# Closing the 32-byte gaps between four large SBUF tiles, and moving one small tile

### What is the reference?

```python
x = x + 0.5 * _swiglu(_rms_norm(x, w['ffn1_norm'][i]), w['ffn1_w_in'][i], w['ffn1_w_out'][i])
h = _rms_norm(x, w['mix_norm'][i])
...  # y = gated-delta mixer (layer 0) or stick-breaking attention (layer 1) of h
x = x + y
x = x + 0.5 * _swiglu(_rms_norm(x, w['ffn2_norm'][i]), w['ffn2_w_in'][i], w['ffn2_w_out'][i])
x = x + (p[i] @ w['ple_w_in'][i]) * jax.nn.sigmoid(
    _rms_norm(x, w['ple_norm'][i]) @ w['ple_w_gate'][i])
```

### What was edited?

It takes out the three gaps of 32 bytes between hx_hi, hx_lo, hid_hi and hid_lo. The name hid0 falls away, since that place is now hx1, and all regions that began at hid0 begin there. hx_lo moves down by 32 bytes, hid_hi and what shares its place by 64, hid_lo and all that lies behind it by 96. zb_page moves out of the place of hx_hi and hx_lo to the tail of SBUF, between v_page1 and ls_page. No instruction and no semaphore is edited.

```diff
@@ -138,22 +138,18 @@
         sqb = whole.take("sqb", [P, 2, T])
         hx0 = whole.at
         hx_hi = whole.take("hx_hi", [P, KD, T], F32R)
-        whole.at += 32
         hx_lo = whole.take("hx_lo", [P, KD, T], F32R)
         hx1 = whole.at
-        whole.at += 32
-        hid0 = whole.at
         hid_hi = whole.take("hid_hi", [P, KD, T], F32R)
-        whole.at += 32
         hid_lo = whole.take("hid_lo", [P, KD, T], F32R)
         tail0 = whole.at
...
-        r = Region(hid0, room)
+        r = Region(hx1, room)
         qkv = r.take("qkv", [P, CT, T])
         gates = r.take("gates", [P, HA, T])
...
@@ -1139,13 +1135,13 @@
         att = r.take("att", [P, ZW])
         minus_tril = r.take("minus_tril", [P, P])
         minus_ones = r.take("minus_ones", [P, P])
-        zb_page = r.take("zb_page", [P, NPG, PGC])
         r = Region(scratch0, hx0)
         k_page = [r.take(f"k_page{n}", [P, D]) for n in range(NPG)]
         v_page = [r.take("v_page0", [P, D])]
         o_sum = r.take("o_sum", [P, NP, TD])
         r = Region(tail1, room)
         v_page.append(r.take("v_page1", [P, D]))
+        zb_page = r.take("zb_page", [P, NPG, PGC])
         ls_page = r.take("ls_page", [P, NPG, PGC])
```

More of the change, by code:

```diff
@@ L140, in program @@
         hx_hi = whole.take("hx_hi", [P, KD, T], F32R)
-        whole.at += 32
         hx_lo = whole.take("hx_lo", [P, KD, T], F32R)
         hx1 = whole.at
-        whole.at += 32
-        hid0 = whole.at
         hid_hi = whole.take("hid_hi", [P, KD, T], F32R)
-        whole.at += 32
         hid_lo = whole.take("hid_lo", [P, KD, T], F32R)
         tail0 = whole.at
-        r = Region(hid0, tail0)
+        r = Region(hx1, tail0)
         x_rows = r.take("x_rows", [P, NT, D])
         gain_rows = r.take("gain_rows", [10 * KD + 1, P])
-        r = Region(hid0, room)
+        r = Region(hx1, room)
         qkv = r.take("qkv", [P, CT, T])
@@ L188, in program @@
                 old_rows = r.take("old_rows", [NB * CP, QKV])
-        vT = Region(hid0, tail0).take("vT", [P, KD, T])
-        tok_out = Region(hid0 + KD * size([P, T]), tail0).take("tok_out", [P, 2, D])
+        vT = Region(hx1, tail0).take("vT", [P, KD, T])
+        tok_out = Region(hx1 + KD * size([P, T]), tail0).take("tok_out", [P, 2, D])
         r = Region(hx0, tail0)
         yT = r.take("yT", [P, KD, T])
-        r = Region(hid0, tail0)
+        r = Region(hx1, tail0)
         qT = r.take("qT", [P, KD, T])
-        pin = Region(hid0, tail0).take("pin", [P, KD, T])
+        pin = Region(hx1, tail0).take("pin", [P, KD, T])
         r = Region(small1, room)
@@ L570, in program @@
         inv_lo = r.take("inv_lo", [P, T], F32R)
-        r = Region(hid0 + 2 * HA * size([P, T]), small0)
+        r = Region(hx1 + 2 * HA * size([P, T]), small0)
         of = r.take("of", [P, 4, T])
```

### What did one profiled run look like?

How to read it: one execution, slowest core, us unless ns; L and a number is a source line. 1 busy time by engine, 2 the same in 40 slices (tenths; PEclk the granted TensorE clock), 3 DMA queues, 4 the chain that set the end, 5 groups by cost and what they waited for, 6 DMA issues and landing times.

```text
span 3091.7 us, 50936 instructions
## 1 busy us (share of the span) xinstructions
PE 2939.6 (95%) x21018; PEld 2804.5 (91%) x21018; DVE 1378.2 (45%) x1701; ACT 895.8 (29%) x1253; POOL 275.2 (9%) x307
## 2 busy tenths in 40 slices
PE   7999999998898889999999999999999999999997
PEld 6999999987887589999999999999967789999997
DVE  4434357735643354343464443434543434333355
ACT  3222234433221132221233232222344423222232
POOL 4000012202230230000010000000100000000011
PEclk9999999998897589999999999999988889999998
DMA  4222222220002213222222332322211212222221
GB/s 117 76 81 82 82 82 82 82 67 1 3 2 57 68 41 88 87 83 82 72 78 80 127 85 81 87 85 72 94 57 65 81 55 82 82 82 82 78 85 44
DMA packets 306823, 225.42 MB, mean 73 GB/s; under 512 B 8014, under 2 KB 300287, under 8 KB 306687
## 3 DMA queue, kind: packets, MB, share of 16 engines
q1 hardware_dynamic: 306674, 224.30, 24.1%
q0 software_dynamic: 64, 0.00, 0.0%
HBM read 212.14 MB, written 12.13 MB: 73 GB/s over the span
## 4 chain that ended last, share of the span: by engine, by line
PE 91%; DVE 4%; issue 1%; ACT 1%; POOL 1%; DMA 1%; another core or an unknown queue 0%; DVEq 0%; SPq 0%; POOLq 0%; ACTq 0%
PE ps L448 73%; PE ps L1005 2%; PE ps L1018 1%; PE ps L1472 1%; PE ps L1512 1%; PE ps L1015 1%; PE ps L1514 1%; PE ps L1451 1%; PE ps L1479 1%; PE ps L1085 1%; PE ps L1519 1%; PE ps L1097 1%; PE ps L1060 1%; PE ps L1441 1%; DVE w_lo L424 1%
## 5 line engine op out<-in xcount | busy, mean ns | idle before, releaser
L448 PE MATMUL ps<-hx_hi,w_hi 128*128 128x320 f32 (+1 forms) x3986 | 860.7, 297 | 13.0 <-DVE hx_lo L1585 8.5
L448 PE MATMUL ps<-hx_lo,w_hi 128*128 128x320 f32 (+1 forms) x3986 | 860.5, 296 | 0.0
L448 PE MATMUL ps<-hx_hi,w_lo 128*128 128x320 f32 (+1 forms) x3986 | 846.1, 293 | 0.0
L414 ACT ACTIVATE w_hi<-raw 128x1024 fp32r<-128x1024 f32 (+2 forms) x378 | 382.0, 1012 | 1317.4 <-PE ps L448 1300.2
L448 PEld LDWEIGHTS ps<-hx_hi,w_hi 128*128 128x128 f32 x3986 | 606.1, 188 | 15.7 <-issue 7.0
L448 PEld LDWEIGHTS ps<-hx_lo,w_hi 128*128 128x128 f32 x3986 | 617.2, 190 | 0.0
L448 PEld LDWEIGHTS ps<-hx_hi,w_lo 128*128 128x128 f32 x3986 | 610.3, 188 | 0.0
L424 DVE TENSOR_TENSOR w_lo<-raw,w_hi 128x1024 fp32r<-128x1024 f32 (+2 forms) x378 | 470.4, 1245 | 120.8 <-ACT w_hi L414 120.5
L448 PE MATMUL ps<-hid_hi,w_hi 128*128 128x320 f32 (+1 forms) x1664 | 358.5, 297 | 11.1 <-DVE of L910 8.3
L448 PE MATMUL ps<-hid_lo,w_hi 128*128 128x320 f32 (+1 forms) x1664 | 357.4, 296 | 0.0
L448 PE MATMUL ps<-hid_hi,w_lo 128*128 128x320 f32 (+1 forms) x1664 | 356.2, 295 | 0.0
(11 more groups left out here) (364 smaller groups left out, 2558.7 us busy)
## 6 DMA issues: line engine op xcount, KB each, us to landing
raw<-in_ffn_w_in SPq DMA_DIRECT2D x176, 512.0 KB, 5.0
raw<-in_ffn_w_out SPq DMA_DIRECT2D x64, 512.0 KB, 4.3
raw<-in_a_w_in SPq DMA_DIRECT2D x33, 512.0 KB, 4.1
raw<-in_ffn_w_out SPq DMA_DIRECT2D x32, 384.0 KB, 3.4
raw<-in_ple_w_gate SPq DMA_DIRECT2D x16, 512.0 KB, 4.1
raw<-in_w_kv SPq DMA_DIRECT2D x16, 512.0 KB, 4.0
k_page<-in_cache_k SPq DMA_DIRECT2D x16, 512.0 KB, 4.1
v_page<-in_cache_v SPq DMA_DIRECT2D x16, 512.0 KB, 4.4
```

Of the source, the lines that this page charges most:

```text
L414: nc.scalar.activation(w_hi[:, m, 0:k], s.view(m, slot), ACT.Copy).then_inc(w_hi_done, 1)
L448: last = nc.tensor.matmul(TILE[m][:, c0:c1], w[:, m, k], h[:, k, c0:c1], start=k == 0 and a == 0, stop=k == k_all - 1 and a == 2)
```

### What were the times without the change?

| | |
|---|---|
| time, median of 3 (range) | 3091.8 us (3089.16 to 3093.57) |
| profiled execution, its time / its span | 3093.57 us / 3091.7 us |
| TensorE matmul busy | 2939.6 us, 95% |
| TensorE weight load busy | 2804.5 us, 91% |
| VectorE busy | 1378.2 us, 45% |
| ScalarE busy | 895.8 us, 29% |
| GpSimd busy | 275.2 us, 9% |
| granted TensorE clock, mean | 0.947 of full speed |

### What was expected?

The prediction took TensorE to bound the kernel, 73% of the chain being one line's split product. With matmuls at 0 and VectorE within 0.85 us, the sum was 0 ± 0.85 us: no change, 3092 us, 8 times in 10 between 3080 and 3112.

### Faster or slower?

The edit cost 0.75% of the run time.

The kernel takes 3114.6 us (3111.27 to 3116.41) against 3090.96 us before: a ratio of 1.0075, 95% interval 1.0057 to 1.0092. It became slower by 0.75% and lies above the range that was forecast, 3080 to 3112 us. Of the profiled executions, the span grew from 3091.7 to 3117.2 us; the second one, with 3119.03 us by its time, lies a little above the four, so the two traces differ by more than the 23.6 us between the medians.

A forecast was written before the change was run, and what follows sets the result against it.

The forecast's parts named there:

- the term of the matmuls: TensorE's split-product matmuls: a pair on hx_lo and one on hx_hi both hold the engine 0.27 us, so 0.
- The term of VectorE: VectorE's writes: hid_lo takes 748 to 753 ns whichever slice, so no conflict; hx_lo's waits a tenth longer would cost 0.85 us.
- the bound of 0.85 us: TensorE's idling that hx_lo ended, 8.5 us: were those waits a tenth longer, it would cost 0.85 us.
- The rival in the prediction: Four tiles 2,048-byte multiples apart collide: 2 ns more for each of 16,950 matmuls, 34 us, about 3126 us; slower overall 0.24.

### Why was the prediction wrong?

**The main cause.** The matmuls of the split product became slower, and the gaps had been what kept them quick. How long a matmul holds TensorE depends on how the address of its moving operand stands to the address of the weights. With the gaps closed, hx_hi, hx_lo, hid_hi and hid_lo all stand a whole multiple of 256 bytes from w_hi and w_lo, and so does every matmul's first column from its weights: hx_hi lies 67,328 = 263 x 256 bytes behind w_hi, a tile has 72 x 256 bytes, a row 9 x 256, the first part of a row 5 x 256, and a block of weights 2 x 256. Six matmuls of one k step (high by high, low by high, high by low weights, each in parts of 320 and 256 columns; a six below, one turn of the loop) then take 800.0 ns on the hx tiles, at a granted clock of 1.00. With the gaps, hx_lo stood 32 bytes off, and they took 793.4 ns; hid_hi stood 64 and hid_lo 96 bytes off, and there it was 794.4 against 801.0 ns. There are 3986 / 2 = 1993 such sixes on hx and 832 on hid, so the estimate is 1993 x 6.6 + 832 x 6.6 = 18.6 us. The stages of these products grew by 17.7 us of 25.3 us between the two traces.

That it is the place relative to the weights is shown by three runs without any gap between the tiles. With all four tiles 32 bytes higher the kernel took 3078.99 us, a six 788 ns. With the two weight tiles moved by 32 bytes and all behind them by 64, zb_page in its old place, it took 3078.94 us, a six 788 ns. With weights and tiles moved together by 32 it took 3112.48 us, a six 800 ns, much as the changed kernel's 3114.6 us. A multiple of 64 bytes alone does not make it slow: with gaps of 64 and 128 bytes every tile stood a multiple of 64 bytes from the weights, and a six took 796.7 ns on hx and 794.5 ns on hid. Whether multiples of 128 make it slow was not tried.

**The step that failed** is the term of the matmuls, put at 0 in a sum of 0 ± 0.85 us; it measured 17.7 us. The prediction saw that a pair of matmuls on hx_lo, 32 bytes off, held the engine 0.27 us, as one on hx_hi did, that the mean durations were 296 and 297 ns, and took it that no matmul's speed hangs on its address. Three things were wrong with that comparison.

- The gain does not stay with the tile that is off. Before the change the pair on hx_lo held the engine 268.3 ns, longer than the 266.7 ns of after; the pair behind it, hx_hi with w_lo, held it 259.2 ns. The sum is shorter by 6.6 ns, and a comparison of hx_lo with hx_hi can't show it.
- A mean duration of pipelined matmuls isn't their pace: from before to after, the mean for hx_lo went from 296 to 297 ns.
- 0.01 us is too coarse: the 6.6 ns are one part in 120 of a six, and come to 0.6% of this kernel. Counting instructions in a long window of pure products at a granted clock of 1.00 shows it: 607 in 80 us before, 602 after.

The trace of the kernel before even held the case without gaps: p_hi and p_lo, the operand of the gated projection, had none between them, and both stand a multiple of 256 bytes from the weights. Its timeline in the short product on p (start us, duration us):

```profile
1582.66 0.43 PE L448 MATMUL ps<-p_hi,w_lo 128*128 128x320 f32 x2
1582.93 0.43 PE L448 MATMUL ps<-p_hi,w_hi 128*128 128x320 f32 x2
1583.19 0.43 PE L448 MATMUL ps<-p_lo,w_hi 128*128 128x320 f32 x2
1583.46 0.43 PE L448 MATMUL ps<-p_hi,w_lo 128*128 128x320 f32 x2
```

The pair with w_lo holds the engine 0.27 us there, where on hx it took 1201.43 - 1201.17 = 0.26 us. Two digits prove little, as the pair of p_hi with w_hi also reads 0.26 us here. But over the whole sixes at a granted clock of 1.00 the median on p was 800 ns in that trace, and on hx 793 ns. That was the sign to follow.

**What was right.** TensorE bounds the kernel, and 73% of the chain is that one line, before and after. Because TensorE has no slack there, 1.1 ns for each of 16,950 matmuls became 0.6% of the time. The term of VectorE was rightly put near 0: hid_lo took 750 ns at the median before and 752 ns after, and the idling of TensorE that hx_lo ended went from 8.5 to 8.8 us. (The 13.0 us of which the prediction took those 8.5 is the idling before one group of that line, high by high on hx, and not before the whole line; the bound of 0.85 us needs only the 8.5.) Whether the move of zb_page costs anything stays open: with it back in its old place attention took 271.2 us with gaps of 64 and 128 bytes between the tiles, and 265.6 us with the weights moved, against 270.9 us after the change.

**The rival in the prediction**, tiles a whole number of 2,048 bytes apart that collide, 2 ns for each matmul and 3126 us, came near in size, by luck, and failed as a mechanism: with the tiles just as far apart, but 32 bytes off the weights, the kernel took 3078.99 us.

**Two reads at once.** The Trainium skill, SBUF — State Buffer, section "A bandwidth-pool intuition that's wrong (but worth ruling out)", gives the loading of weights its own read port, independent of the one for the moving operand. By that alone it should be of no account where the weights lie to the moving operand; here it is worth 3112.48 - 3078.99 = 33.5 us, the time with weights and tiles moved together less that with the tiles and not the weights moved, so the measurement decides: the place of the one against the other sets the pace here. Why it does, no run shows. The Trainium skill, TensorE: Matmul & The Clock Gate, section "Back-to-back issue gap", says that the spacing of matmuls in a real stream of weight loads and matmuls is set by both; the runs agree in so far as the place of the weights against the moving tiles took a six from 800 to 788 ns.

**What stays open.** Why the distance to the weights matters is not settled. The parts of the pattern don't add up simply: every matmul 32 bytes off saves 12 ns a six, only the second part of each row 32 bytes off (the cut at 328, where the lengths change too) saves 20 ns, only those on the low tile 6.6 ns, and gaps of 64 and 128 bytes 3 to 7 ns. The 5.2 us by which attention grew are not explained by the pace of the product. It took 265.7 us before, 270.9 us after, 265.6 us with the weights moved against the tiles and 270.9 us with all moved, but 271.3 us in the quick kernel with one gap between hx_hi and hx_lo, and 268.6 and 268.7 us in the quick ones with the four tiles moved and with the cut at 328. Busy time in attention, before and after (window us; busy us and instructions of PE, PEld, DVE, ACT, POOL; granted clock; DMA share, GB/s):

```profile
2248.00:2514.00 266.00, 255.02 (x1357) 188.08 (x1358) 102.20 (x201) 105.47 (x197) 3.13 (x6) 0.83 0.18 60
```
```profile
2262.00:2533.00 271.00, 258.18 (x1359) 188.55 (x1356) 101.79 (x201) 104.91 (x196) 2.46 (x4) 0.82 0.17 59
```

Here the granted clock goes between its two levels, 1.2 and 2.4 GHz. Summed over the records, attention spent 88.3 us at the lower level before and 95.1 us after. Half of the 6.8 us more, 3.4 of the 5.2 us, is an estimate of what that cost, if TensorE works at half its pace there. It fits the other runs: 88.3 us at the lower level where attention took 265.6 us, and 95.1 us or more in all those with 268.6 us and over. The other 2 us or so remain: with the cut at 328 all SBUF tiles stand where the changed kernel has them, and attention still took 2.2 us less. What brings either about was not tried.

### What carries over to other kernels?

Where TensorE streams float32 matmuls back to back, the offset of the moving operand to the weights is worth trying as a size to tune: 32 bytes on the moving tiles were worth 1.1% here (3112.48 against 3078.99 us, with the weights moved along and without). Cutting the columns at 328 and not at 320, which sets the second part 32 bytes off and changes both lengths, was worth 1.9% (3114.6 against 3056.58 us). Judge the pace of matmuls by counting starts in a long window at one granted clock, over a whole turn of the loop, not by mean durations or by one operand against another. A change of addresses alone can change the time.

### What was not expected of the hardware?

- A matmul's hold on TensorE depends on where the weights lie to the moving operand: 800 ns for six with a multiple of 256 bytes between them, whether both or neither were moved by 32 bytes, and 788 ns with 32 bytes more between them, whichever of the two was moved.
- The same 576 columns of a turn, cut at 328 and not at 320, take 780 ns and not 800 ns.
- The gain shows at the next pair: with only hx_lo off, the pair on it held the engine 1.6 ns longer and the pair behind it 7.5 ns less than with none off.
